# Row maxima of attention taken bank by bank, in a two-layer diffusion trunk

**Profiler page.** How to read it: one execution, slowest core, us unless ns; L and a number is a source line. 1 busy time by engine, 2 the same in 40 slices (tenths; PEclk the granted TensorE clock), 3 DMA queues, 4 the chain that set the end, 5 groups by cost and what they waited for, 6 DMA issues and landing times. The chain is left out here.

```text
span 3628.3 us, 48130 instructions
## 1 busy us (share of the span) xinstructions
PE 3330.1 (92%) x17912; PEld 2929.0 (81%) x17912; DVE 1968.0 (54%) x3040; ACT 751.8 (21%) x1163; POOL 797.9 (22%) x430
## 2 busy tenths in 40 slices
PE   7898887787989999999998988898899999999998
PEld 5887544445979999999988976455488999999998
DVE  7436588887175555555555455666625343334433
ACT  4212333333120000000023223444313000000001
POOL 1311112112222323222212111111221323223220
PEclk9998899899999999999999988999999999999999
DMA  5434523313111222221123335221120111111111
GB/s 189 135 106 121 164 75 111 87 51 91 44 58 59 66 73 66 72 69 58 59 57 99 132 103 142 56 59 45 52 81 27 47 41 46 35 46 45 36 35 52
DMA packets 306212, 271.26 MB, mean 75 GB/s; under 512 B 65778, under 2 KB 268292, under 8 KB 306100
## 3 DMA queue, kind: packets, MB, share of 16 engines
q1 hardware_dynamic: 277248, 234.28, 22.1%
q10 hardware_dynamic: 28852, 35.49, 2.7%
HBM read 221.81 MB, written 48.02 MB: 74 GB/s over the span
## 5 line engine op out<-in xcount | busy, mean ns | idle before, releaser
L1870 PE MATMUL ps<-h_hi,w_hi 128*128 128x384 f32 (+1 forms) x3072 | 1065.2, 347 | 48.4 <-DVE h_lo L1456 30.8
L1871 PE MATMUL ps<-h_lo,w_hi 128*128 128x384 f32 (+1 forms) x3072 | 1043.0, 340 | 0.0
L1872 PE MATMUL ps<-h_hi,w_lo 128*128 128x384 f32 (+1 forms) x3072 | 1042.3, 339 | 0.0
L1870 PEld LDWEIGHTS ps<-h_hi,w_hi 128*128 128x128 f32 (+1 forms) x3072 | 581.9, 189 | 68.1 <-issue 30.3
L1871 PEld LDWEIGHTS ps<-h_lo,w_hi 128*128 128x128 f32 (+1 forms) x3072 | 582.0, 189 | 11.6 <-issue 1.2
L1872 PEld LDWEIGHTS ps<-h_hi,w_lo 128*128 128x128 f32 (+1 forms) x3072 | 581.3, 189 | 3.2
L1791 DVE SCALAR_TENSOR_TENSOR x<-ps,lmod,x 128x384 f32<-128x384 f32 (+2 forms) x768 | 369.4, 512 | 334.9 <-PE ps L1872 334.8
L1829 DVE TENSOR_TENSOR wk<-ps,wk 128x384 f32<-128x384 f32 x132 | 73.5, 557 | 670.5 <-PE ps L1872 666.3
L1346 ACT ACTIVATE wk<-ps 128x384 f32<-128x384 f32 x132 | 64.9, 493 | 1481.2 <-PE ps L1872 1462.4
L1668 DVE TENSOR_REDUCE neg_max<-ps 128x1 f32<-128x1152 f32 x192 | 259.7, 1355 | 202.5 <-PE ps L2200 202.5
L1870 PE MATMUL ps<-act_hi,w_hi 128*128 128x384 f32 x1056 | 358.8, 340 | 0.0
(11 more groups left out here) (278 smaller groups left out, 4200.1 us busy)
## 6 DMA issues: line engine op xcount, KB each, us to landing
w_stage<-in_w_ffn_gate SPq DMA_DIRECT2D x44, 512.0 KB, 3.8
w_stage<-in_w_ffn_up SPq DMA_DIRECT2D x44, 512.0 KB, 3.7
w_stage<-in_w_ffn_down SPq DMA_DIRECT2D x44, 512.0 KB, 3.3
f_buf<-in_w_ada SPq DMA_DIRECT2D x176, 128.0 KB, 2.1
ada_buf<-in_w_ada SPq DMA_DIRECT2D x36, 512.0 KB, 6.1
s_in<-ev_p ACTq DMA_DIRECT2D x66, 192.0 KB, 2.0
w_stage<-in_w_in SPq DMA_DIRECT2D x24, 512.0 KB, 3.8
ada_w<-in_w_ada SPq DMA_DIRECT2D x4, 2048.0 KB, 18.2
```

The costliest lines, as they stand in the source:

```text
L1870: nc.tensor.matmul(out, wh, xh, start=first, stop=False)
L1871: nc.tensor.matmul(out, wh, xl, start=False, stop=False)
L1872: return nc.tensor.matmul(out, wl, xh, start=False, stop=last)
```

**Timings so far.**

| what | value |
|---|---|
| time, median of 3 | 3,624.31 us (3,623.22 to 3,625.34) |
| the profiled execution | 3,630.11 us, its span 3,628.3 us |
| TensorE busy (PE) | 3,330.1 us, 92% of the span |
| VectorE busy (DVE) | 1,968.0 us, 54% |
| ScalarE busy (ACT) | 751.8 us, 21% |
| GpSimd busy (POOL) | 797.9 us, 22% |
| reductions of three banks | 192, 259.7 us busy |

**Task.**

```python
def block_attention(q, k, v, scale):
    ...
    def one_block(qi):
        s = jnp.einsum('bqhgd,bkhd->bhgqk', qi, k, preferred_element_type=jnp.float32) * scale
        p = jax.nn.softmax(s, axis=-1)
        return jnp.einsum('bhgqk,bkhe->bqhge', p.astype(v.dtype), v)
...
mod_lat = (silu_c @ w_ada[l] + b_ada[l])[:, None, :]
```

**Change tried.**

`max_tile` reduces each bank by itself to a partial maximum, waits for a signal per bank, and signals each bank; `max_join` reduces the 8 x 3 partial maxima of a head to the eight negated maxima. `max_scores` signals after each bank and waits for the same bank of the tile before; the openings no longer alternate between two groups of banks. The maxima of a GQA head are taken from the first 64 partitions of `ga` and `ka` alone, after `q_high`. On TensorE the tiles start one score step earlier, and `max_rows` comes ahead of the value group `values(y, half, 1)` (the middle one of three). `ada_sums` is spread: two of its eight slices around tiles 0 and 1, two after tile 3, four after the join. The additions come after tiles 2, 4 and 5 instead of 1, 2 and 5. The turned modulation sums go to bank 7, and only the first use of that bank waits for them. On ScalarE `q_again` comes after the exponential of step 2.

```diff
@@ -169,8 +168,11 @@
 NHEADS = 2 * HEADS
 PAIRS, ADDS, VALUES = KT - 1, KT - 2, 2 * (KT - 1)
 PAIR_BUFS = 6
-OUT_BANK, MAX_BANK, MAX_W = 4, 5, 384
-MAX_BASES = (MAX_BANK, 0)
+ADD_AFTER = {2: 2, 4: 3, 5: 4}
+ADA_AFTER = {0: (0, 1), 1: (1, 2), 3: (2, 4)}
+OUT_BANK, MAX_BANK, MAX_W, MAX_PIECES = 4, 5, 384, 3
+TURN_BANK = 7
+MAX_STEPS = MAX_TILES * MAX_PIECES + 1
 CONSTS = 7
 K_ORDER = [3, 4, 0, 1, 2, 5, 6, 7]
 
@@ -1298,13 +1300,13 @@
                         exp_ctx(y, opens)
                         exp_pair(y, half, 1, opens)
                         ctx_out(y, opens)
-                        if not half:
-                            q_again(p)
                         if more:
                             highs(y + 1, p + half, half == 1, opens)
                         if not opens:
                             out_pair(y - 1, l * HEADS + p - 1 + half, 1 - half)
                         exp_pair(y, half, 2, opens)
+                        if not half:
+                            q_again(p)
                         exp_pair(y, half, 3, opens)
                         if not opens:
                             sum_pair(y - 1)
@@ -1661,16 +1663,21 @@
                     dve.wait_ge(km_loaded, loaded)
                     nc.vector.tensor_copy(mk_hi[:, :], kst_m[:, :]).then_inc(k_high, 1)
 
-                def max_tile(y, t, first=False):
-
-                    dve.wait_ge(max_mm, y * MAX_TILES + t + 1)
-                    bank = MAX_BASES[t % 2 if first else 0]
-                    ins = nc.vector.tensor_reduce(neg_max[:, t:t + 1], ps[:, bank:bank + 3, 0:MAX_W], AX_XY, ALU.max,
-                                                  negate=True)
-                    if t == 0:
-                        ins = nc.vector.tensor_reduce(neg_max[:, MAX_TILES:MAX_TILES + 1],
-                                                      ps[:, MAX_BANK, MAX_W:MAX_W + CTX], AX_X, ALU.max, negate=True)
-                    ins.then_inc(max_done, 1)
+                def max_tile(y, t):
+
+                    for j in range(MAX_PIECES):
+                        dve.wait_ge(max_mm, y * (MAX_TILES * MAX_PIECES) + MAX_PIECES * t + j + 1)
+                        if t == 0 and j == 0:
+                            nc.vector.tensor_reduce(neg_max[:, MAX_TILES:MAX_TILES + 1],
+                                                    ps[:, MAX_BANK, MAX_W:MAX_W + CTX], AX_X, ALU.max, negate=True)
+                        nc.vector.tensor_reduce(part_max[:, t, j:j + 1], ps[:, MAX_BANK + j, 0:MAX_W], AX_X, ALU.max)\
+                            .then_inc(max_done, 1)
+
+                def max_join(y):
+
+                    dve.wait_ge(max_done, y * MAX_STEPS + MAX_STEPS - 1)
+                    nc.vector.tensor_reduce(neg_max[:, 0:MAX_TILES], part_max[:, :, :], AX_X, ALU.max, negate=True)\
+                        .then_inc(max_done, 1)
 
                 def add_pair(y, half, i, first=False):
 
@@ -1686,7 +1693,7 @@
 
                 def mod_add(layer, q, bank):
 
-                    got = ps[:, bank, 0:16].rearrange("p (n c e) -> p n c e", c=2, e=2)[:, :, :, 0]
+                    got = ps[:, bank, MAX_W:MAX_W + 16].rearrange("p (n c e) -> p n c e", c=2, e=2)[:, :, :, 0]
                     dst = mod[:, :, :].rearrange("p (l q n) c -> p l q n c", l=DEPTH, n=4)
                     bias = b_ada_t[:, :].rearrange("p (l q n) -> p l q n", l=DEPTH, n=4)
                     for c in range(2):
@@ -1699,7 +1706,7 @@
                     if has_late(l, p, w):
                         dve.wait_ge(late_mm, late_n(p, w) + 1)
                         layer, q = late_chunk(p, w)
-                        mod_add(layer, q, MAX_BANK).then_inc(late_ev, 1)
+                        mod_add(layer, q, TURN_BANK).then_inc(late_ev, 1)
 
                 def ada_sums(p, w, k0, k1):
 
@@ -1727,17 +1734,16 @@
                             if not opens:
                                 add_pair(y - 1, 1 - half, i)
                         ada_add(p - 1 + half, 1 - half)
-                        ada_sums(p, half, 0, 2)
                         for t in range(MAX_TILES):
                             if more:
                                 max_tile(y + 1, t)
-                            if t == 1:
-                                add_pair(y, half, 2, opens)
-                            if t == 2:
-                                add_pair(y, half, 3)
-                            if t == 5:
-                                add_pair(y, half, 4)
-                        ada_sums(p, half, 2, DK)
+                            if t in ADD_AFTER:
+                                add_pair(y, half, ADD_AFTER[t], opens and t == 2)
+                            if t in (0, 1, 3):
+                                ada_sums(p, half, *ADA_AFTER[t])
+                        if more:
+                            max_join(y + 1)
+                        ada_sums(p, half, 4, DK)
 
                 dve.wait_ge(ev_mm, l * EVJ + E_V)
                 nc.vector.memset(qst_m[96:P, :], 0.0).then_inc(att_const, 1)
@@ -1749,7 +1755,8 @@
                 nc.vector.memset(mv[:, :, VD:VD + 1], 1.0).then_inc(att_const, 1)
                 nc.vector.memset(gv[:, :, VD:VD + 1], 1.0).then_inc(att_const, 1)
                 for t in range(MAX_TILES):
-                    max_tile(l * NHEADS, t, first=True)
+                    max_tile(l * NHEADS, t)
+                max_join(l * NHEADS)
                 nc.vector.memset(kb[64:P, :].bitcast(F32), 0.0).then_inc(att_const, 1)
                 dve.wait_ge(att_const, l * CONSTS + 6)
                 nc.vector.memset(kb[64:65, :].bitcast(F32), 1.0).then_inc(att_const, 1)
@@ -2179,31 +2186,28 @@
                                                p_acc[:, half, 512 * j:512 * (j + 1)], start=True, stop=True)
                     ins.then_inc(sum_mm, 1)
 
-                def max_scores(y, half, t, first=False, after_ada=None):
+                def max_scores(y, half, t, after_ada=None):
 
                     if t == 0:
-                        pe.wait_ge(q_high if half == 0 else q_low, y + 1)
+                        pe.wait_ge(q_high, y + 1)
                         pe.wait_ge(k_high, y + 1)
-                        if after_ada is not None:
-                            pe.wait_ge(late_ev, after_ada)
-                    elif not first:
-                        pe.wait_ge(max_done, y * MAX_TILES + t)
-                    elif t > 1:
-                        pe.wait_ge(max_done, y * MAX_TILES + t - 1)
-                    bank = MAX_BASES[t % 2 if first else 0]
-                    q, k = (mq_hi, mk_hi) if half == 0 else (ga, ka)
+                    q, k = (mq_hi, mk_hi) if half == 0 else (ga[0:64], ka[0:64])
                     if t == 0:
                         nc.tensor.matmul(ps[:, MAX_BANK, MAX_W:MAX_W + CTX], q[:, 0:CTX], k[:, 0:CTX], start=True,
                                          stop=True)
                     qs = slice(CTX + t * P, CTX + (t + 1) * P)
-                    for j in range(3):
-                        ins = nc.tensor.matmul(ps[:, bank + j, 0:MAX_W], q[:, qs],
-                                               k[:, CTX + MAX_W * j:CTX + MAX_W * (j + 1)], start=True, stop=True)
-                    ins.then_inc(max_mm, 1)
+                    for j in range(MAX_PIECES):
+                        if after_ada is not None and t == 0 and MAX_BANK + j == TURN_BANK:
+                            pe.wait_ge(late_ev, after_ada)
+                        if t:
+                            pe.wait_ge(max_done, y * MAX_STEPS + MAX_PIECES * (t - 1) + j + 1)
+                        nc.tensor.matmul(ps[:, MAX_BANK + j, 0:MAX_W], q[:, qs],
+                                         k[:, CTX + MAX_W * j:CTX + MAX_W * (j + 1)], start=True, stop=True)\
+                            .then_inc(max_mm, 1)
 
                 def max_rows(y):
 
-                    pe.wait_ge(max_done, (y + 1) * MAX_TILES)
+                    pe.wait_ge(max_done, (y + 1) * MAX_STEPS)
                     for t in range(MAX_TILES + 1):
                         c0 = max_at + (0 if t == MAX_TILES else CTX + t * P)
                         ins = nc.tensor.transpose(ps_flat[:, c0:c0 + P], neg_max[:, t:t + 1].to_broadcast([P, P]),
@@ -2213,7 +2217,7 @@
                 def ada_turn(p, w):
 
                     pe.wait_ge(late_mac, (late_n(p, w) + 1) * MACS)
-                    turn(ada_acc[:, w], MAX_BANK).then_inc(late_mm, 1)
+                    turn(ada_acc[:, w], TURN_BANK, MAX_W).then_inc(late_mm, 1)
 
                 def pair(p, first=False, last=False):
                     for half in range(2):
@@ -2227,7 +2231,7 @@
 
                         def most(t):
                             if more:
-                                max_scores(y + 1, 1 - half, t, after_ada=late_n(*before) + 1 if ada else None)
+                                max_scores(y + 1, 1 - half, t, late_n(*before) + 1 if ada else None)
 
                         score(0)
                         score(1)
```

(23 more changed lines are left out.)

**After the run.** New time over old: 0.9939, so faster.

The changed kernel takes 3,605.34 us (median of 5, 3,599.01 to 3,608.11) against 3,625.34 us for the kernel before, measured beside it. The ratio is 0.9939, with a 95% interval of 0.9924 to 0.9954: 0.6% faster, about 22 us of 3,625. The profiled executions differ a little more, 3,601.0 us of span against 3,628.3.

What follows compares the result with a forecast made beforehand. The prediction took VectorE to bound the modulation heads, with TensorE's work close to VectorE's maxima and additions in the others. Its terms, -18 - 13 + 5 = -26 us, led to 3,600 us, range 3,580 to 3,617.

Steps and rivals of the forecast that it cites:

- VectorE and TensorE alternate on the banks, and a signal per bank lets them overlap: Attention maxima: TensorE scores a tile in about 0.8 us, VectorE reduces it in 1,355 ns; per bank the two overlap.
- Three pieces of 384 cost 1.65 us instead of 1.36, so 2.5 us more per head: VectorE's reductions: a fixed part of about 0.145 us per piece; eight tiles and the join add about 2.5 us per head.
- The openings lose their two alternating bank groups and pay 2.5 us each: Each layer's opening head: 2.5 us more without the alternating bank groups, +5 us in all.
- The modulation heads, bound by VectorE, save 2 us each by losing idle time: Layer 0's nine modulation heads: from 41.75 us to 39.7 each as bank-refill idle nearly goes, 18 us in all.
- The other heads save 1 us each: Thirteen heads running as in layer 1: TensorE idles 3.3 us per head; 1 us each saved, 13 us in all.
- Earlier rows and the moved query copy stay off the path: Maxima rows placed before the value group and the moved query copy: no effect on the time, 0 us.

**Why the prediction held, and which of its terms did not.**

The main cause of the outcome is the signal per bank. With the reductions per bank and their join alone, the kernel took 3,573.73 us against 3,627.64 (ratio 0.9850, 0.9834 to 0.9867), about 54 us less, mainly out of the waits of TensorE and VectorE for each other. The rest of the change gave about 32 us of it back, so that the whole change ends at 0.9939. That is counted from the old order of work; what the signals are worth within the new order was not tried.

The forecast of 3,600 us was near the measured 3,605.34 by luck. Its terms were 18 us saved in nine heads with modulation sums, 13 us saved in the other heads and 5 us lost in the openings. Measured were 43.5 us saved in eight modulation heads, 16.4 us lost in twelve others (three at the start of layer 0, nine of layer 1) and nothing in the openings: errors of opposite sign.

- *VectorE and TensorE alternate on the banks, and a signal per bank lets them overlap.* Right. With this part alone, TensorE's idle time in nine heads of layer 1 fell from 31.0 to 11.0 us, and VectorE's idle time in a modulation head (a head of layer 0 in which it also makes and adds modulation sums) from 5.3 to 1.9 us.

- *Three pieces of 384 cost 1.65 us instead of 1.36, so 2.5 us more per head.* Mis-sized. One piece does take 548 ns, but pieces that follow each other overlap: 24 of them in a layer's opening took 11.23 us, 468 ns each, or 1.40 us a tile. In the modulation heads VectorE's busy time with this part alone rose by 1.1 us per head (286.09 to 295.13 us over eight).

- *The openings lose their two alternating bank groups and pay 2.5 us each.* Wrong: in layer 0 the time from the first tile's matmul to the first exponential was 18.3 us before (386.37 to 404.71) and 18.2 after (386.20 to 404.39). Layer 1's opening shows the same (18.3 and 18.2). In the kernel before two reductions took 2.62 us there with a wait of 0.15 us before the next two, 1.39 us a tile; the pieces ran without a wait, at 1.40 us a tile.

- *The modulation heads, bound by VectorE, save 2 us each by losing idle time.* They saved 5.4 us (41.1 to 35.6). VectorE's idle time fell by 2.2 us per head, where 4.6 were forecast (5.9 to 1.3): the refill waits went, but 1.7 us of waiting for TensorE to turn the sums and 1.0 us for the first tile came in their place. The other 3.2 us is busy time that the forecast had rising: the additions of the exponentials went from 117.1 us over eight heads (87.4 + 19.9 + 4.9 + 4.9, its four groups) to 80.4 (60.9 + 9.8 + 4.9 + 4.8), since most of them now finish before GpSimd begins its subtractions (five in a row took 11.16 us beside these, 6.25 us ahead of them). Two parts do this together. With the sums back in two blocks these heads took 42.5 us, with TensorE's tiles and rows at their old place 39.3 us; the additions' largest group took 1,823 and 2,049 ns on average then, against 1,268. It is not enough to hold GpSimd back: when it waited for the additions, they fell to 1,222 ns, but the modulation sums slowed instead and VectorE was busy just as long (287.61 us). One more part was not tried by itself: in the kernel before, TensorE idled 50.4 us (27.0 + 23.4) in these heads until VectorE had added the turned sums, and with these in the third bank of a tile that wait is gone in the changed kernel (20.8 us of it were left with TensorE's old order).

- *The other heads save 1 us each.* This is the step that failed: they lost 1.0 us each in layer 1 (282.01 to 291.16 us over nine), and the first three heads of layer 0, of which the third already makes sums, lost 7.2 us together (95.12 to 102.33). The signal per bank alone would have given 2.6 us each (258.70 us over nine). The forecast asked only whether VectorE's total fits beside TensorE's, and passed over the tiles' earlier place: the last two tiles now stand together, TensorE waits for VectorE there (0.74 to 1.16 us), and right behind that wait the clock fell in eight of the nine heads; the mean of the nine went from 1.00 to 0.95. Why it fell is not settled: the kernel before was idle longer in these heads (31.0 us against 19.7) at a clock of 1.00, and one of the nine had the same wait without a fall. Between two kernels that differ in the tiles' place alone, the earlier tiles cost 22 us in these nine heads: 14.2 us of longer TensorE work (256.68 to 270.91, at a clock of 0.96 instead of 1.00) and 7.8 us of idle time. By an estimate from these figures the clock makes 10.7 of the 14.2 us (256.68 divided by 0.96 is 267.4).

- *Earlier rows and the moved query copy stay off the path.* For the rows this is shown: with them alone behind the middle value group again the kernel's ratio was 0.9933 against 0.9939, with intervals that overlap. The query copy was not tried by itself.

How the 32 us divide is only partly settled. Going from the signals alone to all of the change but the new order took the ratio from 0.9850 to 0.9905, about 20 us. That step holds the spread sums, the moved additions, the query copy, the half-height GQA tiles and the wait for the turned sums. In the nine heads of layer 1, where there are no sums, it cost 8.4 us, and TensorE's busy time rose by 9.0. The weight loads below can explain at most half of it: they concern the four MLA heads, beside which the next GQA head's tiles run and which took 31.7 us instead of 30.7, while the five GQA heads, beside which all tiles stayed at full height, took 28.0 instead of 27.2. The other half stays open. The new order then adds about 12 us: minus 29.2 us in the modulation heads, plus 24.1 in nine heads of layer 1, plus 9.1 in the first three of layer 0 (93.21 to 102.33), and more in the others.

**What to carry to other kernels.**

Where two engines alternate on a buffer, split the signal first and measure that alone before moving other work: here one part was worth 54 us alone, and with what came with it 22 were left. When a reordering seems neutral by totals, look at the two or three steps where the slower engine is furthest behind, since in eight of nine heads here the lower clock stood right behind a wait of about 1 us there, and the one head without it was 1.5 us shorter. And before sizing a VectorE stretch, look at what GpSimd does beside it: its subtractions stretched single additions from 1.21 to as much as 3.79 us and, moved in time, two pairs of modulation operations from 0.87 and 1.41 to 3.25 and 3.91 us, while no reduction of a bank out of PSUM took over 559 ns in the changed kernel.

**What the runs showed of the hardware.**

**VectorE beside GpSimd.** Five additions took 11.16 us beside two subtractions of GpSimd and 6.25 us without them; single ones went from 1,212 ns up to 3,787. The Trainium skill, page "SBUF — State Buffer", section "SBUF: two separate sides", says that a VectorE operation with two SBUF inputs and a GpSimd operation that reads SBUF exclude each other for the whole instruction. For the additions the traces agree: an addition of 3.79 us is about its own 1.22 us and a subtraction of 2.6 us in turn.

**Half-height weights were not loaded ahead.** Weight loads in an MLA head of layer 1, in the changed kernel (GQA tiles on 64 partitions) and with the signals alone (on 128):

```profile
2345.52 0.19 PEld L1879 LDWEIGHTS ps<-mq_hi,mk_lo 128*128 128x128 f32 x1
2346.08 0.47 PEld L2204 LDWEIGHTS ps<-ka,ga 64*128 64x128 f32 x3 [0.37 <-issue]
2346.80 0.19 PEld L1877 LDWEIGHTS ps<-mq_hi,mk_hi 128*128 128x128 f32 x1 [0.25 <-issue]
```

```profile
2346.00 0.19 PEld L1881 LDWEIGHTS ps<-mq_hi,mk_lo 128*128 128x128 f32 x1
2346.24 0.59 PEld L2206 LDWEIGHTS ps<-ka,ga 128*128 128x128 f32 x3
2346.82 0.19 PEld L1879 LDWEIGHTS ps<-mq_hi,mk_hi 128*128 128x128 f32 x1
```

On 128 partitions the loads run on while the matmuls do; on 64, the loading sits idle 0.37 us before the tile and 0.25 us after it. A tile and a score start every 2.30 us (2,346.08 to 2,348.38) instead of 1.90 (2,346.24 to 2,348.14). These two kernels differ in their order too, but with the height alone put back in the changed kernel the loads ran on again, 1.92 us apart (2,339.49 to 2,341.41), and TensorE's busy time in nine heads fell by 6.0 us. A tile on half of the partitions therefore cost more of TensorE here, not less.

**Back-to-back reductions.** Pieces of 384 elements out of PSUM last 548 ns in the records but started every 468 ns where nothing held them up (24 of them in 11.23 us).
